# Prompt attention with its scores issued earlier, and the pooling mixer moved into it

### What does this kernel compute?

```python
def layer(h, lp, ...):
    proj = rms_norm(h, lp['norm1_g']) @ lp['w_in']
    pool_out = pool_mixer(proj[..., :256], pool_buf, pos0, lp['pool_w'], lp['pool_scale'])
    att = dilated_attn(rope(q), rope(k), v)        # 6 heads of 64
    rw_out = rwkv_mixer(proj[..., o4:], ...)
    h = h + concatenate([pool_out, att, rw_out]) @ lp['w_out']
    return h + peer_ffn(rms_norm(h, lp['norm2_g']), ...)

# pool_mixer: trailing mean over windows 2, 4, 8, 16 (one for each group of
# 64 channels) minus the token, then a 64 x 64 product for each group, times a scale
diff = sums / cnt - x
y = einsum('blgc,gcd->blgd', diff, w) * scale

# dilated_attn: for (window, dilation) in ((128, 1), (512, 4), (2048, 16)):
# softmax over keys t - j * dilation; the branches are joined by their lse
```

### What does the change do?

In the prompt attention the scores of unit u + 2 are issued ahead of the transposes of unit u. ScalarE writes the exponentials over the masked scores, so that one tile with three buffers replaces two tiles with two each, and VectorE waits for the transposes of unit u - 3 before it writes a buffer again. The pooling mixer's loads, means, product, scaling and store move, unchanged, from the sample attention to the prompt attention: the loads stand behind the load of the counts and ahead of the stores of keys and values and the loads of the cache, the product and the scaling at the end of TensorE's and ScalarE's queues.

```diff
--- before.py
+++ after.py
@@ -478,24 +478,32 @@
     units = [(qt, c) for qt in range(4) for c in range(PAIRS)]
     U = len(units)
     with ExitStack() as ctx:
-        sm = ctx.enter_context(sbuf(nc, "att_s", [P, 2, 2, TP_], F32))
-        pr = ctx.enter_context(sbuf(nc, "att_p", [P, 2, 2, TP_], F32))
+        sm = ctx.enter_context(sbuf(nc, "att_s", [P, 3, 2, TP_], F32))
         pt = ctx.enter_context(sbuf(nc, "att_pt", [P, 2, 2, 4, P], F32))
         st_ = ctx.enter_context(sbuf(nc, "att_stat", [P, 2, 3, 2], F32))
         lc = ctx.enter_context(sbuf(nc, "att_lc", [P, 4, TP_], F32))
         s_ps = ctx.enter_context(psum(nc, "att_sps", [P, 2, 2, TP_], F32))
         t_ps = ctx.enter_context(psum(nc, "att_tps", [P, 2, 4, P], F32))
         o_ps = ctx.enter_context(psum(nc, "att_ops", [P, 2, 512], F32))
+        pooling = Pooling(nc, m, ctx)
+
+        def pooled(n):
+
+            return s_ps[:, n // 2, n % 2, 0:HALF]
+
         with stage(nc, "counts_in", "scored", "maxed", "expd", "normed", "turned", "turned_in", "valued",
-                   "out_in", "dve_step", "stored", "cache_in") as (block, s):
+                   "out_in", "dve_step", "stored", "cache_in", "pool_in", "pool_zeroed",
+                   "pool_filled", "pool_differed", "pool_mapped", "pool_stored", "pool_step") as (block, s):
             @block.sync
             def _(sp):
                 sp.dma_start(lc[:], m.dram.count_prompt).then_inc(s.counts_in, 16)
+                pooling.load(sp, s)
                 sp.dma_start(m.dram.out_k[m.l], m.proj[:, BK:BK + PAIRS, :]).then_inc(s.stored, 16)
                 sp.dma_start(m.dram.out_v[m.l], m.proj[:, BV:BV + PAIRS, :]).then_inc(s.stored, 16)
                 for b in range(2):
                     sp.dma_start(m.dec_k[:, b], m.dram.cache_kT[m.l, b]).then_inc(s.cache_in, 16)
                     sp.dma_start(m.dec_v[:, b], m.dram.cache_v[m.l, b]).then_inc(s.cache_in, 16)
+                pooling.store(sp, s)
                 sp.wait_ge(s.stored, 32)
                 sp.wait_ge(s.cache_in, 64)
 
@@ -519,7 +527,7 @@
                         if u:
                             pe.wait_ge(s.turned_in, 2 * u + a - 1)
                         for b in range(qt + 1):
-                            ins = nc.tensor.transpose(t_ps[:, a, b, :], pr[:, u % 2, a, b * P:(b + 1) * P], m.ident[:])
+                            ins = nc.tensor.transpose(t_ps[:, a, b, :], sm[:, u % 3, a, b * P:(b + 1) * P], m.ident[:])
                         ins.then_inc(s.turned, 1)
 
                 def values(u):
@@ -538,22 +546,21 @@
                 scores(0)
                 scores(1)
                 for u in range(U):
+                    if u + 2 < U:
+                        scores(u + 2)
                     turn(u)
                     if u:
                         values(u - 1)
-                    if u + 2 < U:
-                        scores(u + 2)
                 values(U - 1)
+                pooling.map(pe, s, pooled)
 
             @block.scalar
             def _(act):
                 def exps(u):
                     n = (units[u][0] + 1) * P
                     act.wait_ge(s.maxed, u + 1)
-                    if u >= 2:
-                        act.wait_ge(s.turned, 2 * u - 2)
                     for a in range(2):
-                        ins = nc.scalar.activation(pr[:, u % 2, a, 0:n], sm[:, u % 2, a, 0:n], ACT.Exp,
+                        ins = nc.scalar.activation(sm[:, u % 3, a, 0:n], sm[:, u % 3, a, 0:n], ACT.Exp,
                                                    bias=st_[:, u % 2, 0, a:a + 1], accum_out=st_[:, u % 2, 1, a:a + 1])
                     ins.then_inc(s.expd, 1)
 
@@ -567,6 +574,11 @@
                         act.wait_ge(s.turned, 2 * u + a + 1)
                         nc.scalar.activation(pt[:, u % 2, a, 0:qt + 1, :], t_ps[:, a, 0:qt + 1, :],
                                              ACT.Copy).then_inc(s.turned_in, 1)
+                pooling.collect(act, s, pooled)
+
+            @block.gpsimd
+            def _(pool):
+                pooling.means(pool, s)
 
             @block.vector
             def _(dve):
@@ -577,13 +589,13 @@
                     qt = units[u][0]
                     n = (qt + 1) * P
                     dve.wait_ge(s.scored, u + 1)
-                    if u >= 2:
-                        dve.wait_ge(s.expd, u - 1)
-                    st.link(nc.vector.scalar_tensor_tensor(out=sm[:, u % 2, :, 0:n], in0=s_ps[:, u % 2, :, 0:n],
+                    if u >= 3:
+                        dve.wait_ge(s.turned, 2 * u - 4)
+                    st.link(nc.vector.scalar_tensor_tensor(out=sm[:, u % 3, :, 0:n], in0=s_ps[:, u % 2, :, 0:n],
                                                            scalar=HD ** -0.5,
                                                            in1=lc[:, qt, 0:n].unsqueeze(1).to_broadcast([P, 2, n]),
                                                            op0=ALU.mult, op1=ALU.add))
-                    nc.vector.tensor_reduce(st_[:, u % 2, 0, :], sm[:, u % 2, :, 0:n], X, ALU.max,
+                    nc.vector.tensor_reduce(st_[:, u % 2, 0, :], sm[:, u % 3, :, 0:n], X, ALU.max,
                                             negate=True).then_inc(s.maxed, 1)
 
                 def collect(u):
@@ -598,7 +610,7 @@
                     n = (qt + 1) * P
                     dve.wait_ge(s.expd, u + 1)
                     st.link(nc.vector.reciprocal(st_[:, u % 2, 2, :], st_[:, u % 2, 1, :]))
-                    nc.vector.tensor_tensor(pr[:, u % 2, :, 0:n], pr[:, u % 2, :, 0:n],
+                    nc.vector.tensor_tensor(sm[:, u % 3, :, 0:n], sm[:, u % 3, :, 0:n],
                                             st_[:, u % 2, 2, :].unsqueeze(2).to_broadcast([P, 2, n]),
                                             ALU.mult).then_inc(s.normed, 1)
                     if u + 2 < U:
@@ attend_sample @@
-        pooling = Pooling(nc, m, ctx)
-
-        def pooled(n):
-
-            return s_ps[:, n // 2, n % 2, 0:HALF]
-
...
-                   "turned_in", "valued", "scaled", "back", "back_in", "dve_step", "pool_in", "pool_zeroed",
-                   "pool_filled", "pool_differed", "pool_mapped", "pool_stored", "pool_step") as (block, s):
+                   "turned_in", "valued", "scaled", "back", "back_in", "dve_step") as (block, s):
...
-                pooling.load(sp, s)
...
-                pooling.store(sp, s)
...
-                pooling.map(pe, s, pooled)
...
-                pooling.collect(act, s, pooled)
-
-            @block.gpsimd
-            def _(pool):
-                pooling.means(pool, s)
```

### What did one profiled run look like?

How to read it: one execution, slowest core, us unless ns; L and a number is a source line. 1 busy time by engine, 2 the same in 40 slices (tenths; PEclk the granted TensorE clock), 3 DMA queues, 4 the chain that set the end, 5 groups by cost and what they waited for, 6 DMA issues and landing times. The chain is left out here.

```text
span 5743.6 us, 95970 instructions
## 1 busy us (share of the span) xinstructions
PE 5064.7 (88%) x36954; PEld 4765.4 (83%) x36954; DVE 3304.5 (58%) x6979; ACT 1734.2 (30%) x2850; POOL 345.1 (6%) x190
## 2 busy tenths in 40 slices
PE   6777869699999999999976778696999999999998
PEld 6536749689999999999875366496999999999998
DVE  2355457886555555556723644578865555555577
ACT  2223222286222222222122222223862222222222
POOL 0010005400000000000000100054000000000000
PEclk9877779899999999999987777798999999999999
DMA  2240012167333233234322400121673323333253
GB/s 84 89 150 0 0 50 98 43 189 222 139 119 129 111 125 129 107 121 168 130 69 82 149 0 0 59 91 48 200 224 129 122 114 129 116 120 129 105 178 130
DMA packets 387693, 631.42 MB, mean 110 GB/s; under 512 B 25952, under 2 KB 324448, under 8 KB 345632
## 3 DMA queue, kind: packets, MB, share of 16 engines
q1 hardware_dynamic: 385472, 620.73, 30.7%
q10 hardware_dynamic: 2016, 8.26, 0.4%
HBM read 526.51 MB, written 152.36 MB: 118 GB/s over the span
## 5 line engine op out<-in xcount | busy, mean ns | idle before, releaser
L235 PE MATMUL ex_op<-ex_ah,ex_vl 128*128 128x288 f32 x3584 | 1065.6, 297 | 6.9 <-DVE ex_acc L2117 6.4
L237 PE MATMUL ex_op<-ex_ah,ex_vh 128*128 128x288 f32 x3584 | 1056.5, 295 | 0.0
L236 PE MATMUL ex_op<-ex_al,ex_vh 128*128 128x288 f32 x3584 | 1055.0, 294 | 0.0
L2117 DVE TENSOR_TENSOR ex_acc<-ex_acc,ex_op 128x576 f32<-128x576 f32 x896 | 673.2, 754 | 545.8 <-PE ex_op L237 531.8
L235 PE MATMUL ex_hp<-x_hi,ex_ul 128*128 128x288 f32 x3072 | 906.7, 295 | 16.0 <-PEq L122 15.9
L237 PE MATMUL ex_hp<-x_hi,ex_uh 128*128 128x288 f32 x3072 | 907.7, 295 | 0.0
L236 PE MATMUL ex_hp<-x_lo,ex_uh 128*128 128x288 f32 x3072 | 906.9, 295 | 0.0
L235 PEld LDWEIGHTS ex_op<-ex_ah,ex_vl 128*128 128x128 f32 x3584 | 672.9, 188 | 14.4 <-DVE ex_acc L2117 14.4
L237 PEld LDWEIGHTS ex_op<-ex_ah,ex_vh 128*128 128x128 f32 x3584 | 672.7, 188 | 0.0
L236 PEld LDWEIGHTS ex_op<-ex_al,ex_vh 128*128 128x128 f32 x3584 | 671.8, 187 | 0.0
L235 PEld LDWEIGHTS ex_hp<-x_hi,ex_ul 128*128 128x128 f32 x3072 | 578.4, 188 | 16.6 <-issue 16.3
(11 more groups left out here) (368 smaller groups left out, 9694.4 us busy)
## 6 DMA issues: line engine op xcount, KB each, us to landing
ex_u<-in_peer_uT SPq DMA_DIRECT2D x128, 1024.0 KB, 7.6
ex_v<-in_peer_v SPq DMA_DIRECT2D x128, 1024.0 KB, 6.7
gate_matrix<-g_stage SPq DMA_DIRECT2D x18, 4096.0 KB, 15.9
ex_g<-gate_matrix SPq DMA_DIRECT2D x128, 576.0 KB, 5.0
dec_k<-in_cache_kT SPq DMA_DIRECT2D x16, 1536.0 KB, 11.4
dec_v<-in_cache_v SPq DMA_DIRECT2D x16, 1536.0 KB, 8.3
out_s_k<-in_cache_k_kept SPq DMA_DIRECT2D x128, 190.5 KB, 6.2
out_s_v<-in_cache_v_kept SPq DMA_DIRECT2D x128, 190.5 KB, 6.2
```

The source lines that it names most:

```text
L235: nc.tensor.matmul(out, w_lo, x_hi, start=first, stop=False)
L236: nc.tensor.matmul(out, w_hi, x_lo, start=False, stop=False)
L237: return nc.tensor.matmul(out, w_hi, x_hi, start=False, stop=last)
L2117: nc.vector.tensor_tensor(a, a, o[:, :, 0:HALF], ALU.add).then_inc(s.added, 1)
```

### What were the times without the change?

| What | us |
|---|---|
| Median of 3 runs (lowest to highest) | 5750.16 (5748.87 to 5750.16) |
| Profiled execution, its own time | 5745.42 |
| Span of that execution | 5743.6 |
| TensorE busy | 5064.7 (88%) |
| VectorE busy | 3304.5 (58%) |
| ScalarE busy | 1734.2 (30%) |
| GpSimd busy | 345.1 (6%) |
| First layer's prompt attention, first masking to last output | 230.3 to 305.5 |
| First layer's sample attention and pooling | 306.9 to 400.4 |

### Faster or slower?

New time over old: 0.9881, so faster.

| What | Before | After |
|---|---|---|
| Median (lowest to highest), us | 5750.16 (5748.87 to 5754.58) | 5683.88 (5676.52 to 5685.93) |
| Ratio, 95% interval | | 0.9881 [0.9864, 0.9898] |
| Span of the profiled execution, us | 5743.6 | 5674.7 |
| Prompt attention stage, layer 1 / layer 2, us | 83.0 / 82.9 | 51.0 / 53.2 |
| Sample attention stage, layer 1 / layer 2, us | 95.2 / 94.1 | 90.1 / 91.3 |

The kernel is 66 us faster at the median. A stage is counted from its first load or instruction to the first one of the next stage. The two stages in the two layers lose 32.0 + 29.7 + 5.1 + 2.8 = 69.6 us; the spans differ by 68.9. So the whole gain lies in these stages, and nearly nine tenths of it in the prompt attention.

A forecast was written before the change was run, and what follows sets the result against it. A round trip between TensorE and VectorE was taken to bound the prompt attention; hiding it saves about 22.5 us in each of 2 layers, 45 us, so 5750 - 45 = 5705 us, range 5692 to 5722.

The forecast's parts named there:

- A round trip bounds the stage: Prompt attention: TensorE idles 4.11 of 8.57 us a unit; moving the scores ahead fills that idle time.
- About 10 us of filling, draining and handoffs remain: Prompt attention: an estimated 10 us on top of TensorE's 42.0 us, making some 52 us instead of 75.2.
- TensorE's work becomes the limit, at 42.0 us as recorded: Prompt attention: TensorE's own 42.0 us sets the new stage length, saving 23 us a layer.
- a higher clock: Denser matmuls may be granted a higher clock, so the kernel could reach 5692 us instead of 5705.
- TensorE as the engine that limits: Prompt attention: VectorE finds scores ready and runs beside the transposes, so TensorE's work, 42.0 us, becomes the limit.
- In-place exponentials with a third buffer remove no time: Prompt attention: in-place exponentials remove no work; the third buffer only keeps the extra unit apart.
- The moved pooling mixer costs 0 to 1 us: Sample to prompt attention: 24.9 us of GpSimd work off the path, tail about 4.8 us in both; 0 to 1 lost.
- Its tail: Pooling's 4 matmuls and 4 copies after the last unit: about 4.8 us where it leaves and where it arrives.
- Its GpSimd passes: Pooling's 24.9 us on GpSimd: off the path in both attentions, provided its small loads land early.
- The strongest way to a slower kernel: Prompt attention: GpSimd slows VectorE, nothing is hidden, tail of 4.8 us is added: about 5760 us; slower: 0.02.

The follow-up runs named there:

- The clock alone: The kernel before, order kept, with 130 extra matmuls a layer in TensorE's idle time, their product overwritten unread: 5715.49 us, ratio 0.9944.

### Why the prediction named the cause but came out 21 us too slow

The main cause of the measured outcome is the order of TensorE's queue: with the scores issued ahead of the transposes, and nothing else changed, the kernel took 5676.8 us against 5747.2 before, and with only the old order put back into the changed kernel it took 5750.7. The forecast was 5705 us with 5692 as its lower end, and 5683.9 was measured, outside the range.

- **A round trip bounds the stage (TensorE's scores, VectorE's masking and normalizing, TensorE's transposes, one behind the other), and the new order hides it: right.** VectorE's waits for scores fell from 35.7 to 1.8 us in the first layer's stretch and TensorE's for probabilities from 38.1 to 8.4.
- **About 10 us of filling, draining and handoffs remain: the size came out, by luck.** In the changed kernel TensorE is not busy for 41.75 - 32.44 = 9.3 us of the stretch. But 19.90 - 12.98 = 6.9 us of these lie in the middle part, where TensorE waits for a VectorE that is busy throughout. They are neither filling nor draining.
- **TensorE's work becomes the limit, at 42.0 us as recorded: this is the step that failed.** That busy time was recorded at a mean granted clock of 0.59. With fewer gaps the clock came to 0.79 and the same matmuls took 32.4 us. The two layers' 2 x 9.6 = 19 us are nearly the size of the miss, 21 us. The prediction did name a higher clock, but allowed 13 us for it in all. That more work on TensorE can raise the clock, and that the clock shortens the stretch by itself, is shown by the kernel before with useless matmuls in TensorE's gaps: the clock rose to 0.94, the stretch fell from 75.2 to 61.8 us, and the kernel took 5715.5 us.
- **TensorE as the engine that limits: wrong for most of the stretch, for the same reason.** At the half clock, in the first 14.5 us, TensorE is barely the busiest, with 12.5 us against VectorE's 12.1. Once the clock is full, VectorE is busy for 19.5 of 19.9 us and sets the pace, at 3.90 us a unit where there were 8.57.
- **In-place exponentials with a third buffer remove no time: right.** The order alone, with the old tiles, cut the stretch to 40.3 us; with the new tiles and the pooling left in the sample attention it was 40.4.
- **The moved pooling mixer costs 0 to 1 us: no gain and no clear loss was measured.** With the old order, moving it gave a ratio of 1.0006 [0.9996, 1.0015]. But the reasons given were incomplete. Its tail, forecast at 4.8 us in either place, took 2.75 us in its new place, from the first product to the last scaling. The move is not what shortened it: with the order alone changed it took 2.76 us in its old place, at a granted clock of 1.00 where it had been 0.50. Its GpSimd passes, forecast to be off the path, lengthened VectorE's normalizations: VectorE's busy time in the first layer's stretch was 36.3 us, and 32.6 with the pooling taken out of the prompt attention.
- **The strongest way to a slower kernel, GpSimd slowing VectorE: the mechanism exists, the size was far off.** In the first layer it costs 36.3 - 32.6 = 3.7 us of VectorE's time, of which 41.75 - 40.40 = 1.35 us show in the length of the stretch, against the 75.2 - 40.3 = 34.9 us that the order alone wins.

What is left open: how the 33.4 us of the first layer's stretch divide between order and clock when both act. The clock alone gave 13.4; the order was never run with the clock held down, so the rest is not a measured share. Nor is it shown that the changed kernel is slower than the same one without the pooling's move: 5683.9 and 5671.8 us were measured at different times and their ratios' intervals overlap, though the first layer's stretch and both layers' prompt attention stages were shorter without it. Why the sample attention became up to 4 us shorter with the order alone changed is explained for the first layer's tail, 2.0 us, and open for the rest.

### What carries over to other kernels?

On an in-order queue, issue the work that starts the longest round trip first, as soon as its buffer is free, and the work that waits for another engine after it. Before a busy time is taken as the floor of a faster stage, look at the granted clock at which it was recorded: if it was at half and the change closes the gaps, forecast also with the durations at the full clock, and then ask which engine is the next limit. Work moved to an idle engine still has a price where it reads the same memory as an engine that has become the limit.

### What did the runs show of the hardware?

- The clock can rise because of work that is of no use. TensorE, with gaps of 4.1 us before the transposes of the long units, was granted a mean of 0.59 of full speed over a stretch, and 0.94 with the gaps filled. Its levels are 1.2 and 2.4 GHz; eight transposes took 1.97 us in the kernel before and 1.04 in the one with its gaps filled. By the Trainium skill ("TensorE: Matmul & The Clock Gate", Part 1), the default state is throttled and activity releases the throttle; the two traces agree.
- It took long to rise, and the busy time of a stretch alone does not tell when: in the changed kernel TensorE was busy for 12.51 of the first 14.50 us of the stretch and was granted 0.51, and 1.00 in the 19.9 us behind that. In the kernel with the extra matmuls it was busy for 10.39 of the first 13.40 us, a smaller share, and was granted 0.71. What made the difference is not shown.
- Of VectorE's normalization and masking, GpSimd disturbed the normalization alone. With 1024 elements and both inputs in SBUF it took 1224 ns without GpSimd's means, and 3.65 us beside GpSimd's last subtraction; the masking, with one input in PSUM, took 1217 ns without and 1213 with them. In the other two pairs of the same size the normalization began first and took its usual 1.22 and 1.23 us, and GpSimd's pass was the one that grew. One of these and then the longest pair, in the changed kernel's timeline:

```profile
259.25 1.22 DVE L613 TENSOR_TENSOR att_s<-att_s,att_stat 128x1024 f32<-128x1024 f32 x1
...
259.37 1.38 POOL L448 TENSOR_TENSOR pool_ss<-pool_ts 64x128 f32<-64x128 f32 x1
...
262.30 0.41 POOL L448 TENSOR_TENSOR pool_ss<-pool_ts 64x128 f32<-64x128 f32 x1
...
264.65 2.62 POOL L455 TENSOR_TENSOR pool_diff<-pool_diff,proj 128x1152 f32<-128x1152 f32 x1
264.70 3.65 DVE L613 TENSOR_TENSOR att_s<-att_s,att_stat 128x1024 f32<-128x1024 f32 x1
```

GpSimd's pass at 262.30, with no normalization beside it, took 0.41 us; at 259.37, begun behind a normalization, it took 1.38 and ended 0.28 us after it. The last normalization began 0.05 us behind the subtraction and took 3.65 us, about 2.62 + 1.22. In these pairs the pass that began second lasted about as long as what was left of the first and its own time together. By the Trainium skill ("SBUF — State Buffer", Who interferes with whom), a VectorE instruction with two SBUF inputs contends with a GpSimd instruction that reads SBUF; the traces agree.
